# Query, key and value projections of a latent attention, from float32 products to three products of split operands

## The diff under test

The three weight blocks of the queries, the weights of keys and values, and the normalised latents are each split into a high and a low part; every product becomes three float32r products (high by high, low by high, high by low). ScalarE makes the high parts and GpSimd the low parts (VectorE those of the key and value latents). The query weights are split inside ga, between the masks. The host reorders the columns of `w_ukv` so that all keys stand before all values, and two heads' key weights are one 128-column operand. The swapped rope columns are made in ga instead of behind it; of four block transpositions one stands ahead of the rotations instead of two; the inverse is turned back ahead of pair 12 instead of 10.

```diff
@@ GpSimd, stage ga
+            def query_weights_low(k, c):
+                pool.wait_ge(split_h, unit_of["uq", k] + 1)
+                cols = slice(512 * c, 512 * c + 512)
+                v = units[unit_of["uq", k]][1][:, :, cols]
+                low = pool.tensor_tensor(r12(v), v, r12(UQ_HIGH[:, k:k + 1, cols]), ALU.subtract)
+                if c:
+                    low.then_inc(split_l, 1)
             for v in range(2 * NT):
...
                 pool.tensor_tensor(GU[d], heads(UP if d == 0 else LO), per_head(...), ALU.mult).then_inc(a_gU, 1)
+                if v >= 4:
+                    query_weights_low((v - 4) // 2, v % 2)
             pool.wait_ge(a_gU, 2 * NT)
             pool.nop().then_inc(done["pool"], 1)
+            for c in range(2):
+                query_weights_low(2, c)
+            for k in range(3):
+                pool.wait_ge(m_high, 2 * k + 2)
+                pool.tensor_tensor(r12(CQT[:, k, :]), CQT[:, k, :], r12(CQ_HIGH[:, k, :]), ALU.subtract).then_inc(q_low_x, 1)
+            make_low(["ukv"])
@@ ScalarE, stage ga and after it
             for v in range(2 * NT):
...
+                if v == 2:
+                    swapped(P2, KR0, KR0 + ROPE)
+                    wq = wait_chunk(act, first["mproj"])
+                    swapped(wq.rearrange("p k (h n) -> p (k h) n", n=P), NOPE, QD)
+                    act.wait_ge(rope_in, 2)
+                if 3 <= v < 6:
+                    make_high("uq", v - 3)
...
-            swapped(P2, KR0, KR0 + ROPE)
-            wq = wait_chunk(act, first["mproj"])
-            swapped(wq.rearrange("p k (h n) -> p (k h) n", n=P), NOPE, QD)
             for k in range(3):
                 act.wait_ge(m_tr, k + 1)
                 act.activation(CQT[:, k, :], PS[:, M_BANK[k], :], ACT.Copy,
-                               scale=SM[:, R_QG + k:R_QG + k + 1]).then_inc(m_trq, 1)
+                               scale=SM[:, R_QG + k:R_QG + k + 1]).then_inc(m_high, 1)
+                act.wait_ge(m_high, 2 * k + 1)
+                act.activation(r12(CQ_HIGH[:, k, :]), CQT[:, k, :], ACT.Copy).then_inc(m_high, 1)
+            make_high("ukv")
+            act.wait_ge(m_tr, 6)
+            for k in range(2):
+                act.wait_ge(m_trev, k + 1)
+                act.activation(r12(CKV_HIGH[:, k, :]), CKVT[:, k, :], ACT.Copy).then_inc(m_high, 1)
@@ VectorE, stage mproj
             turn_blocks(0)
-            turn_blocks(1)
             for j in range(H_B):
                 rope_queries(j)
-                if j < 2:
-                    turn_blocks(2 + j)
+                if j == 1:
+                    turn_blocks(1)
+                    for k in range(2):
+                        dve.wait_ge(m_high, 6 + k + 1)
+                        dve.tensor_tensor(r12(CKVT[:, k, :]), CKVT[:, k, :], r12(CKV_HIGH[:, k, :]),
+                                          ALU.subtract).then_inc(m_trev, 1)
+                if j in (3, 5):
+                    turn_blocks((j + 1) // 2)
@@ VectorE, attention
-                if i == 10:
-                    dve.wait_ge(x_ok, 1)
+                if i == 12:
+                    dve.wait_ge(q_low_x, 3 + 1)
@@ TensorE, stage mproj
+            def queries_high(j):
+                to, cols = PS[:, j % 4, :], slice(j * P, j * P + P)
+                for k in range(3):
+                    pe.wait_ge(m_high, 2 * k + 2)
+                    mm(to, r12(UQ_HIGH[:, k, cols]), r12(CQ_HIGH[:, k, :]), start=(k == 0), stop=False)
+                    pe.wait_ge(split_l, unit_of["uq", k] + 1)
+                    mm(to, r12(wq[:, k, cols]), r12(CQ_HIGH[:, k, :]), start=False, stop=False)
+            def queries_low(j):
+                to, cols = PS[:, j % 4, :], slice(j * P, j * P + P)
+                pe.wait_ge(q_low_x, 3)
+                for k in range(3):
+                    last = mm(to, r12(UQ_HIGH[:, k, cols]), r12(CQT[:, k, :]), start=False, stop=(k == 2))
+                last.then_inc(mproj_mm, 1)
+            def bank_free(j):
+                pe.wait_ge(mproj_ev, j - 3)
+                pe.wait_ge(rot_ev, min(j - 3, NQ))
+            for j in range(4):
...
+                queries_high(j)
+            for j in range(4):
+                queries_low(j)
+            for j in range(4, NQ):
+                bank_free(j)
+                queries_high(j)
+                queries_low(j)
+            for j in range(NQ, NQ + H_B // 2):
+                bank_free(j)
...
+                for k in range(2):
+                    for i, (w_, x_) in enumerate(((UKV_HIGH, CKV_HIGH), (wkv, CKV_HIGH), (UKV_HIGH, CKVT))):
+                        two_heads = w_[:, k, P * (j - NQ):P * (j - NQ) + P]
+                        last = mm(PS[:, j % 4, :], r12(two_heads), r12(x_[:, k, :]), start=(k + i == 0),
+                                  stop=(k == 1 and i == 2))
+                last.then_inc(mproj_mm, 1)
+            for t in range(NT):
+                j = NQ + H_B // 2 + t
+                bank_free(j)
...
+                last.then_inc(mproj_mm, 1)
```

More of the change, by code:

```diff
@@ L177, in build @@
         PM = cut(6, T)
-        RTMP = HB[:, 2816:3072]
+        RTMP = AR[:, 15680:15936]
+        UQ_HIGH = HB[:, 0:3 * H_B * P].rearrange("p (k n) -> p k n", k=3)
+        UKV_HIGH = YB[:, :, :].rearrange("p a b -> p (a b)").rearrange("p (k n) -> p k n", k=2)
+        CQ_HIGH = XT[:, 2048:2048 + 3 * T].rearrange("p (k t) -> p k t", k=3)
+        CKV_HIGH = AR[:, 0:2 * T].rearrange("p (k t) -> p k t", k=2)
         PT = [v.rearrange("p (a c n) -> p a c n", a=2, c=4) for v in (AR[:, 4096:4096 + 2 * T], XT[:, 2048:2048 + 2 * T])]
@@ L417, in build @@
             unit_halves(f"tok{c}", "win", 6 + 2 * c, first[f"tok{c}"], (tok_mm, 4 * c + 4))
+        for k in range(3):
+            unit(("uq", k), "win", 0, first["mproj"], lambda w: w[:, k:k + 1, :], (mproj_mm, H_B), UQ_HIGH[:, k, :])
+        unit("ukv", "win", 0, first["mproj"] + 1, lambda w: w, (mproj_mm, H_B + H_B // 2 + NT),
+             UKV_HIGH.rearrange("p k n -> p (k n)"))
         halves[0] += 1
@@ L512, in build @@
         dve_seq, act_seq, pool_seq = sem("dve_seq"), sem("act_seq"), sem("pool_seq")
-        m_trq = sem("mla_query_columns")
         m_sd, m_nrm, m_tr, m_trev = (sem(n) for n in ("mla_sd", "mla_normed", "mla_transposed",
@@ L516, in build @@
         mproj_ev, rot_ev, rope_in = sem("mproj_evacuated"), sem("rope_done"), sem("rope_columns_swapped")
+        m_high = sem("query_latents_and_high_parts")
         att_s, att_max, att_p, att_pn, att_tr, att_pt, att_o, att_oe = (sem(n) for n in (
@@ L531, in build @@
             "decay_sums_mm", "decay_sums", "gU", "seg_mm", "decay", "kk_qk_mm", "M_ready"))
-        x_turned, x_ok = sem("diagonal_blocks_turned"), sem("diagonal_inverse")
+        x_turned, q_low_x = sem("diagonal_blocks_turned"), sem("query_latents_low_and_diagonal_inverse")
         g_ex, g_exe, g_vec, g_lev, g_levr, g_upd, g_inv = (sem(n) for n in (
@@ L807, in _ @@
                 seq(pool.tensor_scalar(XS[:, c, c + 1:32], XS[:, c, c + 1:32], -1.0, None, ALU.mult))
-            pool.nop().then_inc(x_ok, 1)
+            pool.nop().then_inc(q_low_x, 1)
             pool.wait_ge(x_turned, 5)
@@ L931, in make_high @@
             def make_high(*key):
-                u = unit_of[key]
+                u = unit_of[key if len(key) > 1 else key[0]]
                 c, w, high, before, _ = units[u]
@@ L1031, in _, with swapped @@
                            ACT.Exp).then_inc(a_eg, 1)
+            def swapped(v, at, to):
+                of, to = (v[:, :, a:a + ROPE].rearrange("p k (a b c) -> p k a b c", a=2, b=2) for a in (at, to))
+                for b in range(2):
+                    last = act.activation(to[:, :, :, b, :], of[:, :, :, 1 - b, :], ACT.Copy)
+                last.then_inc(rope_in, 1)
             for v in range(2 * NT):
@@ L2420, in _ @@
                 last.then_inc(m_tr, 1)
[L2421 to L2425, removed]
+            NQ = H_B
+            wq, wkv = (wait_chunk(pe, first["mproj"] + i) for i in range(2))
+            def queries_high(j):
[5 more added lines that the diff above has]
+                    mm(to, r12(wq[:, k, cols]), r12(CQ_HIGH[:, k, :]), start=False, stop=False)
@@ new lines, in _ @@
+            for j in range(4):
[6 more added lines that the diff above has]
+                bank_free(j)
+                pe.wait_ge(split_l, unit_of["ukv"] + 1)
+                pe.wait_ge(m_trev, 4)
+                for k in range(2):
[4 more added lines that the diff above has]
+                last.then_inc(mproj_mm, 1)
@@ L2448, in _ @@
+            for t in range(NT):
+                j = NQ + H_B // 2 + t
+                bank_free(j)
+                for k in range(2):
+                    for i, (w_, x_) in enumerate(((UKV_HIGH, CKV_HIGH), (wkv, CKV_HIGH), (UKV_HIGH, CKVT))):
+                        wv = r12(w_[:, k, H_B * NOPE:])
+                        last = mm(PS[:, j % 4, :], r12(x_[:, k, t * P:t * P + P]), wv, start=(k + i == 0),
```

(5 more changed lines are left out.)

## What the kernel has to compute

```python
def mla_project(cq, ckv, kr, q_g, w_uq, kv_g, w_ukv):
    bsz, L, _ = cq.shape
    q = (rmsnorm(cq, q_g) @ w_uq).reshape(bsz, L, B_HEADS, B_NOPE + B_ROPE)      # 8 heads, 64 + 32
    kv = (rmsnorm(ckv, kv_g) @ w_ukv).reshape(bsz, L, B_HEADS, B_NOPE + B_DV)    # 8 heads, 64 + 64
    return q[..., :B_NOPE], q[..., B_NOPE:], kv[..., :B_NOPE], kr, kv[..., B_NOPE:]
```

## The kernel as it stood

| what | value |
|---|---|
| time, median of 3 runs (lowest to highest) | 1865.94 us (1863.74 to 1866.21) |
| profiled execution, span | 1862.5 us |
| TensorE busy | 1749.2 us (94% of the span) |
| VectorE, ScalarE, GpSimd busy | 979.6, 462.8, 412.6 us |
| mean granted TensorE clock | 0.977 |
| DMA moved | 485.67 MB |
| first query product to last value product | 209.1 to 244 us from the span's start |

### Its profile

How to read it: one execution, slowest core, us unless ns; L and a number is a source line. 1 busy time by engine, 2 the same in 40 slices (tenths; PEclk the granted TensorE clock), 3 DMA queues, 4 the chain that set the end, 5 groups by cost and what they waited for, 6 DMA issues and landing times.

```text
span 1862.5 us, 23603 instructions
## 1 busy us (share of the span) xinstructions
PE 1749.2 (94%) x9693; PEld 1045.8 (56%) x9694; DVE 979.6 (53%) x1680; ACT 462.8 (25%) x790; POOL 412.6 (22%) x233
## 2 busy tenths in 40 slices
PE   5999998989999999989988999999999999987987
PEld 2777556878788888888655443333433334322332
DVE  4864766656635434550272765454565544755413
ACT  4333356642222222252262100100010000100111
POOL 1432562442343444443550000000000000000000
PEclk8999998999999999999999999999999999989998
DMA  9345100234555542247218899999999999999995
GB/s 369 124 177 199 52 1 2 92 136 137 203 181 181 182 189 104 90 109 184 69 36 337 371 426 426 389 403 402 427 387 426 426 426 417 410 425 426 425 426 239
DMA packets 105734, 485.67 MB, mean 261 GB/s; under 512 B 26512, under 2 KB 53569, under 8 KB 77949
## 3 DMA queue, kind: packets, MB, share of 16 engines
q1 hardware_dynamic: 105144, 483.02, 65.8%
q10 hardware_dynamic: 453, 0.65, 0.1%
HBM read 482.57 MB, written 1.07 MB: 260 GB/s over the span
## 4 chain that ended last, share of the span: by engine, by line
PE 65%; DMA 8%; DVE 5%; issue 1%; POOL 1%; ACT 1%; SPq 0%; DVEq 0%; POOLq 0%; ACTq 0%
PE PS L2854 17%; PE PS L2892 11%; DMA BIG<-in_od_exp_wu 8%; PE PS L2656 5%; PE PS L2657 5%; PE PS L2660 5%; PE PS L2876 4%; PE PS L2242 3%; PE PS L2244 3%; PE PS L2243 3%; PE PS L2828 2%; PE PS L2774 1%; PE PS L2818 1%; POOL BIG L824 1%; DVE RT L1607 1%
## 5 line engine op out<-in xcount | busy, mean ns | idle before, releaser
L2854 PE MATMUL PS<-BIG,QB 128*64 128x448 f32 x1152 | 228.4, 551 | 19.4 <-DMA BIG<-in_od_exp_wu 14.8
L773 POOL TENSOR_TENSOR BIG_parts<-BIG,QB_parts 128x2048 fp32r<-128x2048 f32 x33 | 156.0, 4728 | 227.1 <-ACT QB_parts L941 226.9
L2892 PE MATMUL PS<-BIG,ZS 128*64 128x512 f32 x840 | 185.0, 593 | 2.5 <-ACT ZS L1354 2.5
L1348 ACT ACTIVATE QB<-PS 64x448 f32<-64x448 f32 x64 | 34.6, 541 | 590.1 <-PE PS L2854 590.1
L2854 PEld LDWEIGHTS PS<-BIG,QB 128*64 128x64 f32 x1152 | 83.3, 139 | 158.9 <-issue 157.6
L773 POOL TENSOR_TENSOR BIG_parts<-BIG,BIG_parts 128x2048 fp32r<-128x2048 f32 (+1 forms) x25 | 114.7, 4588 | 151.5 <-ACT BIG_parts L941 143.8
L2656 PE MATMUL PS<-HB_parts,QB_parts 128*128 128x512 f32 (+1 forms) x384 | 141.0, 373 | 0.4 <-issue 0.4
L2135 DVE STREAM_TRANSPOSE ZS<-CM 32x224 f32<-32x224 f32 x224 | 129.0, 576 | 3.3
L2159 DVE TENSOR_TENSOR CM<-QB,PS 32x448 f32<-32x448 f32 (+1 forms) x46 | 28.3, 615 | 192.8 <-ACT QB L1349 192.6
L2854 PE MATMUL PS<-BIG,HB 128*64 128x448 f32 x608 | 121.7, 557 | 7.8 <-DMA BIG<-in_od_exp_wu 4.6
L2892 PEld LDWEIGHTS PS<-BIG,ZS 128*64 128x64 f32 x840 | 63.8, 137 | 115.0 <-issue 111.9
(11 more groups left out here) (442 smaller groups left out, 3304.6 us busy)
## 6 DMA issues: line engine op xcount, KB each, us to landing
BIG<-in_od_exp_wg SPq DMA_DIRECT2D x55, 1792.0 KB, 18.6
BIG<-in_od_exp_wu SPq DMA_DIRECT2D x55, 1792.0 KB, 22.5
BIG<-in_od_exp_wd SPq DMA_DIRECT2D x50, 1792.0 KB, 19.7
BIG<-in_ada_w SPq DMA_DIRECT2D x24, 2048.0 KB, 8.2
QB<-in_od_exp_wg SPq DMA_DIRECT2D x9, 1792.0 KB, 15.7
XT<-in_od_exp_wu SPq DMA_DIRECT2D x9, 1792.0 KB, 19.6
QB<-in_od_exp_wd SPq DMA_DIRECT2D x7, 1792.0 KB, 10.7
XT<-in_od_exp_wd SPq DMA_DIRECT2D x7, 1792.0 KB, 14.6
```

The source lines that it names most:

```text
L773: pool.tensor_tensor(r12(w), w, r12(high), ALU.subtract).then_inc(split_l, 1)
L2854: last = mm(PS[64 * u:64 * u + 64, c, 0:GROUP], XGS[x][:, 4 * part + k, 0:64], wgu[u][:, k, GROUP * c:GROUP * c + GROUP], start=(part + k ...
L2892: last = mm(PS[64 * n:64 * n + 64, bank, :], HET[:, s % 2, k, r0:r0 + 64], half[:, a, :], start=(k == 0), stop=(k == 6))
```

## Measured

Run time stayed within half a per cent, up by 0.33%.

| | kernel before | changed kernel |
|---|---|---|
| time, median of 6 runs (lowest to highest) | 1865.94 us (1863.74 to 1866.86) | 1871.28 us (1869.09 to 1873.70) |
| ratio, 95% interval | | 1.0033 (1.0023 to 1.0043) |
| profiled span | 1862.5 us | 1871.1 us |
| TensorE's transposes of the latents start (end of "ga") | 205.8 us | 209.3 us |
| ScalarE takes the first query product out | 212.1 us | 219.5 us |

The change is slower by a third of a per cent, some 6 us. In the profiles attention starts 6.5 us later. The single profiles differ by 8.6 us, more than the times do; what comes behind the projections is judged by times and not by one span.

What follows compares the result with a forecast made beforehand. TensorE set the projections' end before; after the split VectorE would bind. First query at 217.5 us, VectorE's work to 236.4 and 6.9 us of products gave 243.3 instead of 244 us: 1865.2 us predicted, range 1861.5 to 1869.0.

Steps and rivals of the forecast that it cites:

- The price of the products: Projections on TensorE: forty float32 products of some 0.87 us become three split products each, 0.68 us, giving back 7.6 us.
- TensorE's gain would not arrive: Projections: most of TensorE's 7.6 us is lost, as the first query finishes 5.5 us later and VectorE binds from there.
- 0.7 us less: End of the projections: the key and value products finish at 243.3 us instead of 244.
- VectorE has ... 18 us again, to 236.4 us: Query stretch: VectorE's 17.46 us of work, less one transposition, plus two subtractions and the eighth rotation, ends at 236.4 us.
- GpSimd's inversion 13 us later: Projections: GpSimd's inversion starts at about 233.5 instead of 220.4 us; the inverse was expected just in time.
- The first finished query: Start of the query stretch: at 217.5 instead of 212 us, through three ScalarE passes, GpSimd's subtractions and the stage's delay.
- The tail of 6.9 us: After VectorE's work to 236.4 us: last key product and four value products, 1.36 us each, to 243.3 us.
- The other side: Attention: late inverse halts VectorE some 3 us, TensorE's lower clock costs 2 us; time 1870 us; slower given 0.18.

## Review

### Why the prediction was wrong

The main cause of the measured 0.33%: GpSimd's eight multiplications by the triangle, which ran ahead of the rotations before, were pushed onto them by the new subtractions, and VectorE's operations with two SBUF inputs are held while such a multiplication runs. With these multiplications alone moved out of the way, into a gap behind attention, the ratio to the kernel before fell from 1.0033 (1.0023 to 1.0043) to 1.0006 (0.9997 to 1.0015), that is some 5 of 6 us by the ratios and 3.4 of 5.3 us by the medians. With the subtractions of the query weights also taken out from between the decay masks it was 0.9996 (0.9987 to 1.0005); that second step is within the noise.

Step by step:

- **The price of the products** (0.23 us for a split product of 512 columns, three in place of one float32 product, 7.6 us less for TensorE alone) was right at full clock: the starts lie 0.23 us apart.
- **That TensorE's gain would not arrive, since the first query comes later and VectorE binds from there,** was right as a mechanism. With the multiplications in the gap and the query weights' subtractions behind the decay masks, VectorE was busy for 17.08 us from 217 to 235 us and TensorE for 12.98. Attention started at 243.8 us instead of 244.8, and the time was level; I had forecast 0.7 us less.
- **"VectorE has ... 18 us again, to 236.4 us" is the step that failed.** The work was counted right and its pace was not. The rotations and what stands between them took 23.3 us, 220.1 to 243.4. With the multiplications elsewhere they took 18.3 us, and each operation with two SBUF inputs 0.42 us instead of up to 1.40. (236.4 also stands 0.9 us above 217.5 plus 18, without a term for it; from ScalarE's first take-out to the first rotation the changed kernel had 0.6 us.) I had reckoned with GpSimd's inversion 13 us later (it was 20.5, at 240.8 us) and asked only whether the inverse would be late; I did not ask what GpSimd's other work would now run beside. The rotation's first operation, which has an input in PSUM, stayed at 0.43 us throughout. The Trainium skill, GPSIMD Engine Reference, section Key points, says that GpSimd shares its SBUF interfaces with VectorE, with contention for instructions that have two SBUF inputs or run in a two-port mode. This case's traces agree: a mean of 0.64 and 0.66 us instead of 0.42 for the two lines with two SBUF inputs.
- **The first finished query was put 5.5 us later, at 217.5; it was 7.4 us later, at 219.5.** The terms that I had named for it, three ScalarE passes of 0.55 us and two subtractions of 1.15, add up to 4.0 us only; they took 0.63 and 1.26 us each, and three subtractions, not two, stood ahead of a decay mask. The stage before was held up by 3.5 us: TensorE waited 1.59 us for decay masks queued behind subtractions, and then had the lower clock (0.52 granted) for 3.5 us. With the subtractions behind the masks the stage ended 3.1 us earlier at full clock. This alone, however, left the time at 1.0026 (1.0016 to 1.0036), since the rotations collided all the more.
- **The tail of 6.9 us** behind the last rotation was 7.2.
- **The other side, as I named it,** was a late inverse that halts attention. It did not come: GpSimd had ended the inversion at 288.2 us and VectorE turned it back at 291.2, having waited for scores. The lower clock did come: 0.52 in the stage before and 0.70 from 234 to 239 us. TensorE was idle for a fifth of the projections (busy for 30.9 of 38.8 us), not for a third. 1870 us was near the measured 1871.3 by luck, for a cause that I had not named.

That the collision alone was not enough is shown by the kernel before: with its multiplications held back onto the rotations, their operations grew as much (mean 0.61 and 0.68 us) and the time stayed at 0.9997 (0.9987 to 1.0007). There TensorE set the end and VectorE had 3.8 us to spare. The change needed both: products that make VectorE the engine that binds, and a neighbour that slows it.

Open: attention lasts 57.9 us in the changed kernel and 56.8 before; the multiplications do not do it, as it still lasts 57.9 us with them in the gap, and whether turning the inverse back two pairs later does was not tried. With the query weights' subtractions behind the masks as well it lasted 59.1 us, at a mean clock of 0.94 instead of 0.97; why stays open too.

### What to carry to other kernels

When work is put into the queue of an engine that is not critical, list what it pushes back and what that will then run beside; the added work may be harmless and the displaced work not. VectorE operations with both inputs in SBUF should be kept apart from long GpSimd operations wherever VectorE binds, and it is enough to find GpSimd a gap: here one behind attention. A product that frees the engine that binds gains only up to the next engine's work, so count that engine's work at the pace it will have, not at the pace that it had while it was waiting.

### What the runs showed of the hardware

- A GpSimd multiplication of 128x512 (1.27 us with VectorE's rotations elsewhere) held VectorE operations of 32x256 with two SBUF inputs to 0.88 to 1.40 us instead of 0.42 in the changed kernel. Each of the five held ones ended 0.28 us after a GpSimd operation ended, as if it waited for that end. Beside a GpSimd subtraction of 2048 columns (4.60 us) one took 1.45 us. GpSimd is slowed as well: 1.40 us on the mean for the first six of the eight and 1.71 for the last two.
- Short GpSimd operations did little harm: beside the inversion's steps of 0.27 to 0.69 us the same VectorE operations of the kernel before took 0.42 to 0.61 us.
- Scaling 128x256 in SBUF by a column, with one tensor input, is held in the same way: 2.52 us for two beside multiplications instead of 0.68, and 1.63 beside GpSimd operations of 0.72 us. Transposing 32x1024 in SBUF on VectorE was not held: 2.04 us beside the multiplications and 1.95 to 2.01 behind them in the changed kernel.
- Two waits of TensorE, 0.49 and 1.10 us, were followed by 3.5 us at a granted clock of 0.52, the lower of the two levels (1.2 instead of 2.4 GHz), in which eight products took 1.97 us instead of 1.05.
